# Probabilities times values of the samples' attention as four column tiles of 32 rows

**Profiler page.** One profiled execution on the slowest core, in us unless ns is written; L12 is line 12 of the kernel. 1 busy time (PEld: TensorE's weight loads), 2 busy tenths in 40 slices (PEclk: granted clock), 3 DMA queues, 4 the chain that ended last, 5 costly groups with the idle time before them and its releaser, 6 DMA issues.

```text
span 2902.4 us, 42303 instructions
## 1 busy us (share of the span) xinstructions
PE 2530.6 (87%) x15731; PEld 2228.7 (77%) x15731; DVE 1358.6 (47%) x2746; ACT 687.7 (24%) x1187; POOL 678.2 (23%) x515
## 2 busy tenths in 40 slices
PE   3968999996867788979969895879899999999996
PEld 3968889995756676857756663879898888889894
DVE  5036999995466666123334445321612222222226
ACT  3024221112234444112223333110311110101011
POOL 5211222221100000100011010221544343434333
PEclk9979999998999999989989996889899999999999
DMA  5142331323211110245644435241111111111101
GB/s 197 54 106 56 95 106 42 120 89 81 87 56 38 36 43 24 70 157 175 181 140 155 139 124 187 80 163 50 44 44 44 43 43 43 40 35 42 43 29 62
DMA packets 174266, 244.03 MB, mean 84 GB/s; under 512 B 44401, under 2 KB 150034, under 8 KB 164754
## 3 DMA queue, kind: packets, MB, share of 16 engines
q1 hardware_dynamic: 140498, 204.03, 21.9%
q10 hardware_dynamic: 33600, 37.80, 3.8%
HBM read 180.00 MB, written 59.08 MB: 82 GB/s over the span
## 4 chain that ended last, share of the span: by engine, by line
PE 53%; DVE 22%; issue 8%; ACT 4%; SPq 4%; DMA 4%; DVEq 3%; POOL 2%; ACTq 0%; POOLq 0%; PEldq 0%
DVE masks L1738 7%; PE ps L1256 4%; PE ps L1255 4%; PE ps L1257 4%; PE ps L1277 4%; PE ps L1276 4%; PE ps L1275 4%; DVE maskS L1738 3%; PE ps L787 2%; PE ps L788 2%; PE ps L789 2%; PE ps L865 2%; PE ps L866 2%; PE ps L867 2%; PE ps L974 2%
## 5 line engine op out<-in xcount | busy, mean ns | idle before, releaser
L417 POOL TENSOR_TENSOR pool_go<-pool_go 128x1 f32<-128x1 f32 x73 | 16.2, 222 | 1985.6 <-PE ps L867 930.1
L2134 DVE TENSOR_TENSOR res<-res,ps 128x512 f32<-128x512 f32 (+1 forms) x270 | 184.6, 686 | 516.7 <-PE ps L1277 516.7
L422 POOL TENSOR_TENSOR w_lo<-raw,w_hi 128x512 fp32r<-128x512 f32 x292 | 378.0, 1326 | 10.5
L865 PE MATMUL ps<-xt_hi,w_hi 128*128 128x368 f32 x768 | 260.6, 339 | 5.6 <-ACT kT L1366 5.3
L1255 PE MATMUL ps<-xt_hi,w_hi 128*128 128x368 f32 x768 | 253.7, 330 | 4.0 <-SPq L374 4.0
L866 PE MATMUL ps<-xt_lo,w_hi 128*128 128x368 f32 x768 | 255.4, 333 | 0.0
L867 PE MATMUL ps<-xt_hi,w_lo 128*128 128x368 f32 x768 | 254.4, 331 | 0.0
L1256 PE MATMUL ps<-xt_lo,w_hi 128*128 128x368 f32 x768 | 254.2, 331 | 0.0
L1257 PE MATMUL ps<-xt_hi,w_lo 128*128 128x368 f32 x768 | 253.7, 330 | 0.0
L1275 PE MATMUL ps<-w_hi,a_hi 128*128 128x512 f32 (+1 forms) x576 | 227.0, 394 | 8.5 <-DVE res L2134 8.5
L1277 PE MATMUL ps<-w_lo,a_hi 128*128 128x512 f32 (+1 forms) x576 | 227.0, 394 | 0.0
(11 more groups left out here) (296 smaller groups left out, 5924.1 us busy)
## 6 DMA issues: line engine op xcount, KB each, us to landing
raw<-w_stream SPq DMA_DIRECT2D x73, 1024.0 KB, 5.0
kpg<-cache_k SPq DMA_DIRECT2D x128, 128.0 KB, 2.2
qT_d<-kT ACTq DMA_DIRECT2D x48, 184.0 KB, 1.9
gate_d<-kT ACTq DMA_DIRECT2D x48, 184.0 KB, 1.9
gst<-gate_d SPq DMA_DIRECT2D x16, 552.0 KB, 5.2
gvog_d<-kT ACTq DMA_DIRECT2D x64, 128.0 KB, 1.9
qraw<-qT_d SPq DMA_DIRECT2D x64, 128.0 KB, 2.9
vpg<-cache_v ACTq DMA_DIRECT2D x64, 128.0 KB, 2.7
```

The source lines that it names most:

```text
L422: last = pool.tensor_tensor(w_lo[:, s, part], raw[:, s, part], w_hi[:, s, part].bitcast(F32), ALU.subtract)
L865: pe.matmul(out, hi, xt_hi[:, k, cols], start=k == 0, stop=False)
```

**Old kernel.**

| | us |
|---|---|
| median of 3 executions | 2904.61 (2902.66 to 2908.83) |
| the profiled execution | 2904.36 |
| its span in the profile | 2902.4 |
| TensorE busy | 2530.6 (87%) |
| VectorE busy | 1358.6 (47%) |
| ScalarE busy | 687.7 (24%) |
| GpSimd busy | 678.2 (23%) |

**Reference program.**

```python
def gathered_attention(q, k_sel, v_sel, valid):
    B, Q, H, hd = q.shape
    qg = q.reshape(B, Q, N_KV_HEADS, H // N_KV_HEADS, hd)
    s = jnp.einsum('bqngd,bqknd->bqngk', qg, k_sel).astype(jnp.float32) * hd ** -0.5
    s = jnp.where(valid[:, :, None, None, :], s, -jnp.inf)
    p = jax.nn.softmax(s, axis=-1).astype(v_sel.dtype)
    return jnp.einsum('bqngk,bqknd->bqngd', p, v_sel).reshape(B, Q, H * hd)
```

**Modification.** Each product of a transposed tile of probabilities with a tile of values is cut into four: the 32 columns of the stationary tile that belong to key-value head n go with the 64 value columns of that head, into rows 32n to 32n+31 of PSUM, all at the same 64 columns. The products with columns of other heads are no longer computed. The four copies to `oS` become one over all 128 rows.

```diff
@@ -1090,9 +1090,11 @@
                         pe.wait_ge(vg_in[j], 64 * (b + 1))
                     wid = P if j < 4 else DS
                     for m in range(4 if j < 4 else 1):
-                        last = pe.matmul(ps[:, 4, DS:DS + NKV * HD], ptS[:wid, j % 2, P * m:P * m + P],
-                                         vpg[:, j, m, :] if j < 4 else vnew[:, b % 2, :],
-                                         start=j == 0 and m == 0, stop=j == 4)
+                        for n in range(NKV):
+                            rows, cols = slice(32 * n, 32 * n + 32), slice(HD * n, HD * n + HD)
+                            last = pe.matmul(ps[rows, 4, DS:DS + HD], ptS[:wid, j % 2, P * m + 32 * n:P * m + 32 * n + 32],
+                                             vpg[:, j, m, cols] if j < 4 else vnew[:, b % 2, cols],
+                                             start=j == 0 and m == 0, stop=j == 4)
                     last.then_inc(d_o if j == 4 else s_done, 1)
 
                 ptr(0)
@@ -1940,10 +1942,7 @@
                         att_lo(0)
                         att_lo(1)
                 dve.wait_ge(d_o, b + 1)
-                for n in range(NKV):
-                    rows = slice(32 * n, 32 * n + 32)
-                    last = dve.tensor_copy(oS[rows, :, :], ps[rows, 4, DS + HD * n:DS + HD * n + HD][:, None, :].broadcast_to((32, 2, HD)))
-                last.then_inc(d_oc, 1)
+                dve.tensor_copy(oS[:, :, :], ps[:, 4, DS:DS + HD][:, None, :].broadcast_to((P, 2, HD))).then_inc(d_oc, 1)
             o_out(DB - 1)
             for c in range(2, KC):
                 att_lo(c)
```

**After the run.** About level: a run takes 0.35% less time than it did.

| | before | after |
|---|---|---|
| median | 2906.84 us (20 executions) | 2897.8 us (20 executions) |
| ratio to before | | 0.9965, 95% interval 0.9956 to 0.9974 |
| the profiled execution, its span | 2904.36, 2902.4 us | 2895.87, 2893.7 us |
| first score maximum to the first VectorE instruction of the next stage | 1267.96 to 1519.43, 251.5 us | 1273.62 to 1514.04, 240.4 us |

The last row is the stretch in which the changed code runs. It is 11.1 us shorter. A score maximum is VectorE's first step on a sample's finished scores. Outside the stretch the code is the same in both, yet the changed execution was 5.7 us later where the stretch begins and 3.3 us shorter behind it; so moments inside the stretch are compared by their distance from its start. The two medians lie 9.0 us apart, and the ratio makes 10 us.

What follows compares the result with a forecast made beforehand. TensorE was taken as busy almost throughout the sample loop, with SyncE's issuing letting only part of its saving through. Six samples' 6 us, the seventh's 3.5 and the last's 1.5 made 11 us: 2894 us, range 2888 to 2903.

Steps and rivals of the forecast that it cites:

- strips run side by side, 26 ns from one matmul record to the next: TensorE's value products: 32 records 26 ns apart make 0.85 us, 0.9 us less a group, 3.5 us less a sample.
- SyncE's issuing of page loads lets only part of the gain through: Sample loop: SyncE's waits beyond its gaps let 6 us through in the first six samples; the seventh keeps 3.5 us.
- the last sample gives 1.5 us: Last sample: fourth group saves about 1.8 us, output copies 0.8; of these 2.6 perhaps 1.5 survive the loads behind.
- the copies: Last sample's output: four copies, 1.19 us, become one and save 0.8 us.
- The strongest way to the other side: Value products: no overlap, 60 ns a record, group 1.9 us, loop loses 0.5 us a sample, about 2909 us; slower 0.07.

**Why the forecast time was right, and where its terms were off.**

The forecast was 2894 us, an 11 us gain, in a range of 2888 to 2903. Measured were 2897.8 us against 2906.84, ratio 0.9965 (0.9956 to 0.9974), a gain of 9 us by the medians and 10 us by the ratio. The mechanism held; that the total came so close is partly luck, since several terms were off and cancelled.

The profiles are compared over the stretch of the samples' attention, which went from 251.5 to 240.4 us, and in it from one sample's score maximum (VectorE's first step on its finished scores) to the next one's.

**The main cause.** Four strips of 32 rows run side by side on TensorE. From the start of a group of value products (four key tiles) to TensorE's next work it went from about 1.8 us to 0.58, and TensorE's value products from 68.5 to 24.3 us in all. Of these 44 us only 11 reached the end, because the loads of the next pages did not come sooner: SyncE needs 27 to 29 us to issue one sample's pages, at about 1 us each, and that replaced TensorE's work as the length of the loop. Moving a quarter of the value-page issues, 4 us a sample, from SyncE to ScalarE brought the changed kernel to 2873.77 us (0.9884). The same move in the kernel before gave 0.9996 (0.9986 to 1.0006).

**Step: strips run side by side, 26 ns from one matmul record to the next.** Right in kind, too cautious in size. The 26 ns came from matmuls of 64 columns in two strips; with four they start 14 ns apart, so a group holds TensorE for 0.58 us and not 0.85. With the same matmuls ordered one strip after the other they start 38 ns apart, a group of 32 records lasts 1.39 us instead of 0.65, and the kernel gains only half as much (0.9983). The Trainium skill, TensorEngine Tiling (Array Packing), "Key Properties", says that different tiles can load weights and multiply in parallel; the 14 ns with alternating strips, against 38 ns with strips in a row, agree.

**Step: SyncE's issuing of page loads lets only part of the gain through.** Right, and it decides the size. But the split by samples was wrong. The first sample was to give 2.3 us and gave 4.9 (from the first to the second score maximum, 37.5 us became 32.6): its long wait for key pages, 7.9 us before and 7.7 after, lies ahead of its value products and stayed, and behind it all four shorter groups counted. The next five were to give 3.7 us together and gave 1.6: their periods of 28.5 us became 27.7, 29.4, 28.0, 27.2 and 28.6. In the two that gained nothing SyncE also issues a weight load, which takes 0.43 us and a gap of 0.8 or 1.3 us in its queue. The seventh was to keep 3.5 us, as no more key pages lay ahead, and gave 2.55: TensorE still waited 2.6 us for key pages in it, against 0.5 before. The sum is 9.1 us against 9.5 forecast.

**Step: the clock.** The forecast left it out. TensorE's waits for key pages rose from 9.8 to 25.3 us in the stretch. After one wait of 3.83 us the granted clock was 0.51 over 5 us, the level of 1.2 GHz, and a matmul of the projection that fills TensorE's gaps took 0.51 us instead of 0.33. Before, the mean granted clock was 0.91 in the first sample and 1.00 in the next six; after, it was 0.88 to 0.94 in each of the first six and 1.00 in the seventh. The same fill matmuls and key transposes took 10.3 us more in all. Part of that lies under SyncE's issuing and costs nothing further; how much, no run separates. With one value group issued by ScalarE the waits for key pages were 3.2 us in all.

**Step: the last sample gives 1.5 us.** About right in sum: it gave 2.0 us. Its first three groups hid behind ScalarE's late copy, as said: the wait for that copy rose from 8.50 to 11.44 us. The two sizes behind it were off. Its last product group was to save 1.8 us and saved 2.7 (3.78 to 1.08 us), its copies saved 0.9 (1.19 to 0.29). About half of what was saved was given back at the loads of attention rows behind it: the final wait of the stage rose from 10.8 to 12.8 us.

**Step: the copies.** One copy of 128 rows in place of four of 32 was forecast to matter in the last sample alone. With the four copies put back the kernel ran at 0.9962 (0.9950 to 0.9974), no different from the changed kernel.

**The strongest way to the other side**, that four times as many instructions would not overlap and take 60 ns each, did not come about: even in one strip after the other a record took 38 ns. Its price was also a little low: 32 records at 60 ns against 1.75 us a group make 0.7 us a sample, not 0.5.

**What to carry to other kernels.**

When one side of a loop gets much faster, read the other side's issue queue. Here SyncE's queue then issued almost without a pause, its issue times and gaps (27 to 29 us) became the length of the loop, and the gain stopped there. Spread the issues before or together with the faster compute; alone in the kernel before, the spreading was worth nothing measurable (0.9996), and behind the strips it was worth 24 us, over twice the change's own 10. For small column tiles, let neighbouring matmuls go to different strips: here the order alone made 14 ns a record into 38.

**What was not expected of the hardware.**

- Float32 records of 64 columns in four strips of 32 rows start 14 ns apart; in one strip after the other they start 38 ns apart. The 0.22 us between starts of 256-column records in the full width would make 55 ns in proportion, an estimate.
- A page load of 128 KB, its address read at run time, held SyncE's queue for about 1.0 us (16 in 17.1 us). The Trainium skill, DMA: Bandwidth & Descriptors, "Issuing engines are not separate DMA queues", says that issuing from several engines saves only the sequencer's time, usually small beside the DMA. That it saves only this agrees with the runs; here it was not small, since 4 us a sample moved to ScalarE took the time from 0.9965 to 0.9884.
- A copy of 32 rows by 128 elements from PSUM took VectorE 287 ns, one of 128 rows 292 ns.
